# Attention of a decoder layer, pair of heads by pair of heads, with scores of three pairs as products of high and low halves

### What does this kernel compute?

```python
def prompt_attention(q, k, v):
    ...
        s = jnp.einsum('bqhd,bkhd->bhqk', qi, k, preferred_element_type=F32)
        qpos = bi * qb_size + jnp.arange(qb_size)
        s = jnp.where(kpos[None, :] <= qpos[:, None], s, -jnp.inf)
        p = jax.nn.softmax(s, axis=-1)
        return jnp.einsum('bhqk,bkhd->bqhd', p.astype(v.dtype), v)
...
    o_b = attend(q, k, v).reshape(B, T, MLA_VW) * jax.nn.silu(g_b)
    y = jnp.concatenate([o_a, o_b], axis=-1) @ w_out
```

### What does the change do?

The attention goes pair of heads by pair of heads. Within a pair, units of wide tiles (one head each) and of narrow tiles (both heads) take turns; a unit of a narrow tile has 2 heads now where the two narrowest had 4, so core 0 has 48 units in place of 44. The scores of the first pair are made as before. Those of the other three pairs (heads 2 to 7) are three products of float32r halves. The halves are made during the attention, in 8 pieces of 96x512 for each pair, 24 in all: ScalarE writes the high half at the end of its work for a unit, VectorE then the low half, into the space of the float32 original. TensorE waits for the pieces that a unit needs.

```diff
--- before.py
+++ after.py
@@ -967,13 +967,23 @@
 
 
 
-HEADS = (4, 4, 2, 2, 1, 1, 1, 1)
+HEADS = (2, 2, 2, 2, 1, 1, 1, 1)
 
 
 def attention_units(tiles):
 
-    order = [tiles - 2, tiles - 1] + list(reversed(range(tiles - 2)))
-    return [(i, h) for i in order for h in range(0, HM, HEADS[i])]
+    units = []
+    for pair in range(HM // 2):
+        wide = [i for i in reversed(range(tiles)) if HEADS[i] == 1]
+        narrow = [i for i in range(tiles) if HEADS[i] == 2]
+        if pair == 0:
+            wide[0:2] = reversed(wide[0:2])
+        if not wide:
+            narrow = [tiles - 2, 0, tiles - 1, 1] if pair == 0 else narrow[::-1]
+        lists = (narrow, wide) if pair == HM // 2 - 1 else (wide, narrow)
+        mixed = [i for two in itertools.zip_longest(*lists) for i in two if i is not None]
+        units += [(i, h) for i in mixed for h in range(2 * pair, 2 * pair + 2, HEADS[i])]
+    return units
 
 
 def scores_of(ps, i):
@@ -988,6 +998,18 @@
             w = min(512, (i + 1) * P - a)
             mm = pe.matmul(scores_of(ps, i)[:, e, a:a + w], QT[:, h + e, i * P:(i + 1) * P], KT[:, h + e, a:a + w],
                            start=True, stop=True)
+    return mm
+
+
+def split_score_unit(pe, ps, QT, KT, i, h):
+
+    (qh, ql), (kh, kl) = QT, KT
+    for e in range(HEADS[i]):
+        for a in range(0, (i + 1) * P, 512):
+            w = min(512, (i + 1) * P - a)
+            for part, (x, y) in enumerate(((qh, kh), (qh, kl), (ql, kh))):
+                mm = pe.matmul(scores_of(ps, i)[:, e, a:a + w], x[:, e, i * P:(i + 1) * P], y[:, e, a:a + w],
+                               start=(part == 0), stop=(part == 2))
     return mm
 
 
@@ -1212,13 +1234,40 @@
     c.retire(first_sem)
 
 
-def prompt_attention(c, d, big, QT, KT, VB, gbT, s, causal, mx, out_w):
+def prompt_attention(c, d, big, QT, KT, highs, lows, VB, gbT, s, causal, mx, out_w):
 
     first_sem = len(c.own)
     nc = c.nc
     SEQ, TILES, cols = c.seq, c.tiles, c.cols
     units = attention_units(TILES)
     N = len(units)
+    KT_high, QT_high = highs
+    QT_low, KT_low = lows
+    U = N // (HM // 2)
+    pieces = []
+    for pair in range(1, HM // 2):
+        for e in range(2):
+            for a in range(0, SEQ, 512):
+                pieces.append((pair * U, (pair - 1) * U, ("K", pair, e, slice(a, min(a + 512, SEQ)))))
+        for hi in range(TILES, 0, -2):
+            tiles = range(max(0, hi - 2), hi)
+            mine = [n for n, (i, h) in enumerate(units) if h // 2 == pair and i in tiles]
+            last = [n for n, (i, h) in enumerate(units) if h // 2 == pair - 1 and i in tiles]
+            pieces.append((mine[0], 0 if pair == 1 else last[-1] + 1, ("Q", pair, tiles, slice(tiles[0] * P, hi * P))))
+    pieces.sort(key=lambda piece: piece[0:2])
+    pieces_of, made_by, waiting, placed = [[] for _ in range(N)], [0] * N, list(pieces), 0
+    for n in range(N):
+        for piece in [piece for piece in waiting if piece[1] <= n][:1 if U > 10 else 2]:
+            assert piece[0] >= n + 2
+            pieces_of[n].append((placed, piece[2]))
+            waiting.remove(piece)
+            placed += 1
+            for m, (i, h) in enumerate(units):
+                what, pair, which, _ = piece[2]
+                if h // 2 == pair and (i in which if what == "Q" else HEADS[i] > 1 or h % 2 == which):
+                    made_by[m] = placed
+    assert not waiting
+
     blocks = [[(h + e, j) for e in range(HEADS[i]) for j in range(i + 1)] for i, h in units]
     parts, order = [[] for _ in units], []
     for n in range(N):
@@ -1249,7 +1298,7 @@
         prT = c.sb(ctx, "prT", [P, 4, 8, P])
         den = c.sb(ctx, "den", [P, TILES * HM])
         rden = c.sb(ctx, "att_rden", [P, TILES * HM])
-        diag = c.sb(ctx, "att_diag", [P, 2, 4, P])
+        diag = c.sb(ctx, "att_diag", [P, 2, 2, P])
         gr = c.sb(ctx, "att_gr", [P, 2, P])
         pt = [c.ps(ctx, f"att_pt{i}", [P, 4, P]) for i in range(2)]
         po = [c.ps(ctx, f"att_po{i}", [P, 4, P]) for i in range(2)]
@@ -1257,6 +1306,15 @@
         scored, maxed, exped, inverted, spread = (c.sem("att_" + n) for n in ("scored", "maxed", "exped", "inverted", "spread"))
         turned, kept_act, kept_dve = c.sem("p_turned"), c.sem("p_kept_act"), c.sem("p_kept_dve")
         valued, weighed = c.sem("valued"), c.sem("weighed")
+        qk_high, qk_low = c.sem("att_qk_high"), c.sem("att_qk_low")
+
+        def piece_at(piece):
+
+            what, pair, which, at = piece
+            if what == "K":
+                return KT[:, 2 * pair + which, at], KT_high[:, pair % 2, which, at], KT_low[:, 2 * pair + which, at]
+            heads_of = slice(2 * pair, 2 * pair + 2)
+            return QT[:, heads_of, at], QT_high[:, :, at], QT_low[:, heads_of, at]
 
         def heads(n):
             return scores_of(s[n % 2], units[n][0])
@@ -1287,7 +1345,13 @@
                     i, h = units[n]
                     if n >= 2:
                         pe.wait_ge(exped, n - 1)
-                    score_unit(pe, s[n % 2], QT, KT, i, h).then_inc(scored, 1)
+                    if h < 2:
+                        score_unit(pe, s[n % 2], QT, KT, i, h).then_inc(scored, 1)
+                        return
+                    pe.wait_ge(qk_low, made_by[n])
+                    of, e = slice(h, h + HEADS[i]), slice(h % 2, h % 2 + HEADS[i])
+                    split_score_unit(pe, s[n % 2], (QT_high[:, e, :], QT_low[:, of, :]),
+                                     (KT_high[:, h // 2 % 2, e, :], KT_low[:, of, :]), i, h).then_inc(scored, 1)
 
                 def turn(n):
                     pe.wait_ge(exped, n + 1)
@@ -1370,6 +1434,9 @@
                             _, lo, hi = order[at]
                             act.wait_ge(turned, at + 1)
                             act.activation(prT[:, n % 4, lo:hi, :], pt[at % 2][:, 0:hi - lo, :], ACT.Copy).then_inc(kept_act, 1)
+                    for _, piece in pieces_of[n]:
+                        whole, high, _ = piece_at(piece)
+                        split_high(act, high, whole).then_inc(qk_high, 1)
 
             @block.vector
             def _(dve):
@@ -1411,6 +1478,10 @@
                         for g, _, ends in slots[n - 1]:
                             if ends:
                                 weigh(g)
+                    for k, piece in pieces_of[n] if n < N else ():
+                        whole, high, low = piece_at(piece)
+                        dve.wait_ge(qk_high, k + 1)
+                        split_low(dve, low, whole, high).then_inc(qk_low, 1)
     c.retire(first_sem)
 
 
@@ -3579,6 +3650,8 @@
                     score_ps = [c.ps(m, f"scores{i}", [P, 2, 512]) for i in range(2)]
                     causal = c.sb(m, "causal", [P, P])
                     mx = c.sb(m, "score_maxima", [P, TILES * HM])
+                    with ExitStack() as place:
+                        lows = [c.sb(place, name + "_low", [QKD, HM, SEQ], F32R) for name in ("QT", "KT")]
                     QT = c.sb(m, "QT", [QKD, HM, SEQ])
                     KT = c.sb(m, "KT", [QKD, HM, SEQ])
                     VB = c.sb(m, "VB", [P, TILES, HM * VD])
@@ -3587,6 +3660,9 @@
                     with ExitStack() as place:
                         xl_odd = c.sb(place, "x_odd_low", [P, KC, SEQ], F32R, "right")
                     big = c.sb(both, "big", [P, KC, SEQ], F32, "right")
+                    with ExitStack() as place:
+                        highs = (c.sb(place, "KT_high", [QKD, 2, 2, SEQ], F32R, "right"),
+                                 c.sb(place, "QT_high", [QKD, 2, SEQ], F32R, "right"))
                     first = c.sb(both, "wu0", [P, KC, P], F32, "right"), c.sb(both, "wg0", [P, KC, P], F32, "right")
 
                     with ExitStack() as place:
@@ -3598,7 +3674,7 @@
                     out_w.add_raw([raw[:, k, :] for k in range(2)])
                     out_w.add_parts(both, "out0_w_ahead", out_w.ahead, "right")
                     gbT = c.sb(m, "gbT", [P, HM // 2, SEQ])
-                    prompt_attention(c, d, big, QT, KT, VB, gbT, score_ps, causal, mx, out_w)
+                    prompt_attention(c, d, big, QT, KT, highs, lows, VB, gbT, score_ps, causal, mx, out_w)
 
                 with ExitStack() as place:
                     odd = Split(c, c.sb(place, "x_odd_high", [P, KC, DM], F32R, "right"), xl_odd, big)
```

### What did one profiled run look like?

How to read it: one execution, slowest core, us unless ns; L and a number is a source line. 1 busy time by engine, 2 the same in 40 slices (tenths; PEclk the granted TensorE clock), 3 DMA queues, 4 the chain that set the end, 5 groups by cost and what they waited for, 6 DMA issues and landing times. The chain is left out here.

```text
span 836.1 us, 11552 instructions; the slowest of 8 cores (30.5 to 836.1 us)
## 1 busy us (share of the span) xinstructions
PE 781.7 (93%) x4444; PEld 620.6 (74%) x4444; DVE 478.1 (57%) x768; ACT 419.1 (50%) x661; POOL 169.3 (20%) x186
## 2 busy tenths in 40 slices
PE   5999999998999878997999998979999899999996
PEld 3878899776777777896667766758888688887872
DVE  5441212266355545997666666763324477789982
ACT  5431124576111353666544554543324459999990
POOL 2510000000122221333113122422100223252200
PEclk9999999999999997999999999989999999999999
DMA  8933223213122373000700000047222553121240
GB/s 290 319 55 64 55 72 108 76 38 110 64 67 82 101 234 76 20 13 5 248 1 2 1 1 2 2 134 219 73 79 76 154 139 98 53 72 55 75 178 29
DMA packets 69010, 74.03 MB, mean 89 GB/s; under 512 B 5442, under 2 KB 53714, under 8 KB 68946
## 3 DMA queue, kind: packets, MB, share of 16 engines
q1 hardware_dynamic: 64050, 66.32, 26.7%
q10 hardware_dynamic: 4896, 6.89, 2.3%
HBM read 58.23 MB, written 14.96 MB: 88 GB/s over the span
## 5 line engine op out<-in xcount | busy, mean ns | idle before, releaser
L786 PE MATMUL l_pz<-l_w_even_high,l_x_even_high 128*128 128x512 f32 (+2 forms) x256 | 95.9, 375 | 13.5 <-DVE l_w_even_low L197 12.3
L2815 PE MATMUL l_rg_u<-l_x_odd_high,l_rg_w_parts 128*128 128x512 f32 x320 | 102.4, 391 | 3.3 <-DVE l_x_odd_low L197 3.3
L786 PE MATMUL l_pz<-l_w_even_low,l_x_even_high 128*128 128x512 f32 (+2 forms) x256 | 93.2, 364 | 0.0
L786 PE MATMUL l_pz<-l_w_even_high,l_x_even_low 128*128 128x512 f32 (+2 forms) x256 | 93.2, 364 | 0.0
L989 PE MATMUL l_scores<-l_KT,l_QT 96*128 96x512 f32 (+3 forms) x192 | 74.4, 515 | 1.8 <-ACT l_KT L1141 1.8
L2815 PEld LDWEIGHTS l_rg_u<-l_x_odd_high,l_rg_w_parts 128*128 128x128 f32 x320 | 60.1, 188 | 16.8 <-DVE l_x_odd_low L197 4.0
L786 PEld LDWEIGHTS l_pz<-l_w_even_high,l_x_even_high 128*128 128x128 f32 x256 | 49.2, 192 | 23.1 <-DVE l_x_even_low L197 10.1
L2815 PE MATMUL l_rg_u<-l_x_odd_low,l_rg_w_parts 128*128 128x512 f32 x160 | 62.5, 391 | 0.0
L1344 POOL TENSOR_SCALAR l_att_diag<-l_ident,l_att_rden 128x128 f32<-128x128 f32 x64 | 37.7, 602 | 118.6 <-DVE l_att_rden L1402 116.1
L1363 ACT ACTIVATE l_pr<-l_scores,l_score_maxima 128x896 f32<-128x896 f32 (+7 forms) x64 | 47.0, 738 | 20.9 <-DVE l_score_maxima L1000 20.1
L197 DVE TENSOR_TENSOR l_w_even_low<-l_w_even,l_w_even_high 128x512 fp32r<-128x512 f32 (+2 forms) x40 | 23.5, 619 | 55.6 <-ACT l_w_even_high L192 55.5
(11 more groups left out here) (288 smaller groups left out, 1757.4 us busy)
## 6 DMA issues: line engine op xcount, KB each, us to landing
l_w_even<-in_w_in_even SPq DMA_DIRECT2D x24, 256.0 KB, 3.3
l_out_w_raw<-in_w_out_even SPq DMA_DIRECT2D x8, 512.0 KB, 4.9
l_out_res<-in_x_p SPq DMA_DIRECT2D x8, 512.0 KB, 4.3
mid_l_x_mid<-l_out_y SPq DMA_DIRECT2D x8, 512.0 KB, 2.9
l_out_w_raw<-in_w_in_odd SPq DMA_DIRECT2D x7, 512.0 KB, 6.2
l_qm<-in_x_p SPq DMA_DIRECT2D x6, 512.0 KB, 8.7
l_out_w_late<-in_w_out_odd SPq DMA_DIRECT2D x3, 1024.0 KB, 13.3
l_x_even_low_space<-mid_l_cqk SPq DMA_DIRECT2D x8, 320.0 KB, 5.0
```

The lines of the kernel that those rows point to most:

```text
L786: mm = pe.matmul(z[:, 0, 0:n], x[:, k, i * P:(i + 1) * P], w[:, m % PARTS, 0:n], start=(k == 0 and part == 0), stop=(k == KC - 1 and part ...
L2815: mm = pe.matmul(out, w[:, k, :], x[:, k, ts], start=(k == 0 and part == 0), stop=(k == KC - 1 and part == 2))
```

### How fast was the old version?

| what | value |
|---|---|
| time, median of 3 runs | 839.11 us (838.64 to 839.27) |
| the profiled execution | 838.04 us, span 836.1 us on core 0 |
| next cores | 754.8 us (core 2), 711.6 us (core 7) |
| granted TensorE clock, core 0, whole span | 0.979 |
| busy on core 0: TensorE, VectorE, ScalarE, GpSimd | 781.7, 478.1, 419.1, 169.3 us |
| score matmuls on core 0 | 388.2 to 542.5 us of the span |

### What happened to the run time?

Change in run time: +1.6%.

The kernel became slower: 852.59 us (851.91 to 853.31) against 838.88 us in the same comparison, a ratio of 1.0164 with a 95% interval of 1.0146 to 1.0181. The profiled execution has a span of 850.8 us on core 0, 14.7 us more than before. The ratios here and further down compare executions in the faster of the chip's two states alone, while a median counts every execution. All of the loss arises in the attention: the last product with the gate, which ends the attention, started at 550.6 us before and starts at 565.9 us now.

The account below looks back on a forecast made before the run. The prediction took TensorE to bound the attention of core 0, which sets the time. Its terms, 11.8 - 3 - 2 + 2, made about 9 us off, so 830 us, range 821 to 840.

Parts of the forecast that it names:

- cheaper scores: Attention scores of six heads on TensorE: three float32r products cost 0.43 ns less a column over 27,648 columns, 11.8 us off.
- something given back by the narrowest products: Score products of 128 columns, if each took as long as one of 512: 5.8 us given back; half taken, 3 us.
- a cost of the halves: 24 pieces on VectorE and ScalarE: late pieces or delayed maxima stall TensorE, 2 us lost.
- a gain from taking wide and narrow units in turn: Order of attention units: alternating wide and narrow tiles fills gaps that narrow tiles left at the end, 2 us gained.
- TensorE bounds the attention: Attention of core 0: TensorE sets the pace, busy all of 20.00 us in a middle stretch, VectorE 13.17, ScalarE 9.66.
- The rival that the prediction named as strongest: Every piece stands in the chain from scores to exponentials: 29 us against 11.8 saved, 856 us; slower given 0.14.

### Why was the prediction wrong?

It said 830 us and faster; measured were 852.6 us, 13.7 us slower. It added up four terms: cheaper scores, something given back by the narrowest products, a cost of the halves, and a gain from taking wide and narrow units in turn. The first two came out together although both prices behind them were misread, the third is not contradicted, and the last had the wrong sign and was the largest of all.

- **TensorE bounds the attention: true of the kernel before, not of the kernel after.** Before, TensorE was busy all of 20.00 us in the stretch from 440 to 460 us; after, 17.59. The prediction read a full engine in the old order and took it for a property of the attention. It was one of the old order, in which every round of wide units held scores, transposes and value products for TensorE.
- **Cheaper scores, 11.8 us less 3 for the products of 128 columns: the difference came out, its parts did not.** With three float32r products alone, in the old order and with no halves made, the kernel took 831.4 us, a ratio of 0.9905 (0.9871 to 0.9938): 8.0 us off against 8.8 forecast. But the prices of 1.70 ns a column before and 1.27 ns after were both read wrongly. The old one was the mean of 1.40 and 1.21 us over 768 columns, and the second of the two units has 640 columns, as its records in the kernel before show:

```profile
L989 PE MATMUL l_scores<-l_KT,l_QT x4: 272/434/697, 474.0 to 475.0; 96*128 96x512 f32 x2, 96*128 96x128 f32 x2
```

  Every unit of 768 columns took 1.39 to 1.40 us, 1.82 ns a column. The new price rested on two stretches of 40 us taken as float32r products alone. The one with 184 products has 16 of 128 columns and other work among them; the one with 279 has 113 of 512 columns and 166 small ones of other work, and none of the 288 and 400 columns that the prediction named. Products of 512 columns start 0.23 us apart, not 0.217, and the first of a unit takes longer, 0.32 us in the changed kernel. So the three products of a unit of 768 columns took 1.16 us in the median, where the next work followed at once, 1.51 ns a column. By the timelines of the kernel before and of the one with the products alone, a unit of one head saves 0.33 us at 1,024 columns, 0.27 at 896, 0.23 at 768 and 0.10 at 640. With 0.31 ns a column in place of 0.43, and 2 us given back as below, the sum would be 6.6 us by estimate. The interval of the measured gain, 5.2 to 10.8 us, does not tell that from 8.8, so the good match is in part luck.

  The products of 128 columns did not fall to the time that the rate of those of 512 gives. In the timeline of TensorE of the changed kernel with its value products moved they start 0.11 us apart:

```profile
475.86 0.27 PE L1011 MATMUL l_scores<-l_KT_high,l_QT_high 96*128 96x128 f32 x1
475.97 0.27 PE L1011 MATMUL l_scores<-l_KT_low,l_QT_high 96*128 96x128 f32 x1
476.08 0.27 PE L1011 MATMUL l_scores<-l_KT_high,l_QT_low 96*128 96x128 f32 x1
```

  Three of them make 0.33 us for 128 columns, against 0.17 us at the rate of long products, so by estimate the twelve groups of three give back 12 x 0.16, about 2 us, where the prediction took 3. The Trainium skill ("TensorE: Matmul & The Clock Gate", section "LDWEIGHTS (loading the stationary operand)") puts a load of 128 columns of the stationary operand at 128/1.2, 107 ns. The trace agrees as to spacing: each of these products has a load of its own, and the loads, too, start 0.11 us apart, though each is recorded with 0.19 us.
- **The pieces of halves, 2 us: the runs do not contradict the size, and do not resolve it.** The changed kernel without its 24 pieces took 852.8 us, the same; its profiled attention ended 4.4 us earlier. With most of the gaps closed by a change of one line (told below) in both, products and pieces together bring 0.0063 of the time (0.9951 against 1.0014), 5.3 us, where the products alone bring 8.0; the difference, 2.7 us, is inside the intervals. The rival that the prediction named as strongest, all pieces in the chain for 29 us and so 856 us, did not happen: that its number lies near the measured one is chance.
- **Wide and narrow units in turn fill gaps, 2 us gained: this step failed.** The new order alone, with plain scores and no halves, took 856.2 us, a ratio of 1.0209 (1.0147 to 1.0270): 17.5 us lost. The prediction supposed that wide neighbours would fill the idle time of TensorE at the narrow tiles. It did not look at what TensorE has to do between the scores of a unit and its transposes. The way over mask, maximum and exponentials takes 2.9 us for a unit of 2 x 384 columns. In the old order TensorE filled this time at the wide units, before whose transposes it did not idle from the fourth unit on, with the scores of the next unit, the transposes of the unit before and half a group of value products. In the new one a narrow unit follows two wide ones, and the value products of a wide pair and of a narrow unit fall into the same two rounds of three. The third round, in which the narrow unit waits for its exponentials, has none, and behind it TensorE idles before the transposes of the narrow unit, 1.25 us at the unit of 2 x 384 columns.

**The main cause is that schedule of the value products.** With one line changed, so that the value products of a narrow unit are made one round later, the order alone went from 856.2 to 841.9 us (ratio 1.0209 to 1.0014) and the full change from 852.6 to 836.4 us (1.0164 to 0.9951), with no instruction taken away on any engine. TensorE's wait for exponentials fell from 24.4 to 9.9 us in the latter, against 5.7 us before the change. Of the 24.4 us, 15.9 lay before the transposes of narrow units and 4.3 before those of the wide unit right behind one; with the line it was 3.7 and 0.7 (all but the first three units of the timeline). In the new order the cheaper products shortened for the most part work that no longer set the time: the kernel with three products and no halves (852.8 us) is 3 us from that with plain scores (856.2 us), within their intervals.

The Trainium skill ("Perfetto Trace Analysis", section "Optimization Strategies") says: "When the matmul engine is idle waiting for other engines to finish their work, optimize those engines that are blocking the critical path to keep the matmul engine going." The traces agree that this wait was the one that counted. Here it went without those engines becoming any faster: the way over them was 2.9 us with either schedule, and TensorE was given its other work at the right place.

Some of the loss lies in the clock. With the new order alone the granted clock of TensorE was 0.94 and 0.89 in the mean from 500 to 540 us, where 1.00 is 2.4 GHz and 0.5 is 1.2 GHz, so parts of these stretches ran at the lower level. With the value products moved it was 1.00 in both stretches, where TensorE was busier (the three columns behind the engines' busy times are the clock, the DMA share and GB/s). First the order alone, then with the line:

```profile
500.00:520.00 20.00, 16.28 (x133) 11.51 (x128) 11.26 (x34) 9.13 (x24) 4.73 (x8) 0.94 0.01 1
520.00:540.00 20.00, 17.69 (x127) 12.00 (x127) 11.34 (x30) 6.59 (x14) 3.54 (x6) 0.89 0.00 1
```
```profile
500.00:520.00 20.00, 18.75 (x151) 12.52 (x149) 12.82 (x37) 9.34 (x22) 4.73 (x8) 1.00 0.01 1
520.00:540.00 20.00, 20.00 (x158) 13.38 (x158) 14.02 (x39) 9.92 (x22) 4.73 (x8) 1.00 0.01 2
```

That is 20 us x (0.06 + 0.11), 3.4 us at full speed; over the other stretches from 380 to 580 us the two kernels lose about the same to the clock. TensorE's idle time from 384 to 576 us (192 us less its busy time) is 14.8 us before, 26.5 in the order alone and 13.9 with the line. The two differences from the line, 12.6 and 3.4 us, are about what the end of the attention moved by (566.4 to 551.6 us, 14.8 us). In the changed kernel the idle time was 33.3 us and with the line 16.0, and 3.6 us of clock, counted in the same way from 380 to 580 us, came back as well; its attention ended 17.0 us earlier. That the gaps lowered the clock is not shown by a run of its own.

What stays open: even with the line, the new order is no faster than the old one with plain scores (ratio 1.0014, 0.9994 to 1.0034), so the 2 us that it was to gain at the narrow tiles did not show. Why the kernel with the wide units of a pair first comes out at 1.0014 (0.9981 to 1.0046), and not at the gain of its products, was only read from its waits (10.2 us for exponentials, 6.2 us for the buffer of the value products) and not tried.

### What carries over to other kernels?

An engine can be full in a loop of several engines only because of the order of the loop. Before units of different sizes are put side by side, write down for each round what the engine has to do between handing a unit over and getting it back, and compare that with the way over the others. When work on the bounding engine is made cheaper and the order is changed in one step, price the two apart; here one was worth 8 us and the other cost 17. When TensorE waits, look first for work of its own that is due anyway and can be moved into the wait: one line gave 16 us.

### What did the runs show of the hardware?

The plain float32 scores of a unit of 768 columns took 1.39 to 1.40 us, and three float32r products of such a unit 1.13 to 1.20 us. Float32r products of 512 columns follow each other at 0.23 us, of 256 columns at 0.11 to 0.12 us, and of 128 columns at 0.11 us too in the rows shown, where a quarter of the time of 512 columns would be 0.06 us. So splitting into three paid less for a unit of 640 columns (1.18 to 1.08 us), which has a product of 128 columns, than for one of 768.
